# Expert order by one expert per partition inside the first gather, and the unit list one stage forward

### Which function is being tuned?

```python
def hierarchical_moe(h, w_rg, b_rg, w_re, b_re, w1, w3, w2):
    ...
    _, g_sel = lax.top_k(g_logits, 1)
    ...
    top_l, top_i = lax.top_k(e_in, TOPK_IN_GROUP)
    wts = jax.nn.softmax(top_l, axis=-1) * jnp.take_along_axis(p_group, g_sel, axis=1)
    eid = g_sel * EXPERTS_PER_GROUP + top_i
    y = grouped_expert_ffn(xt, eid.reshape(-1), wts.reshape(-1), w1, w3, w2)
# per expert e: (silu(x @ w1[e]) * (x @ w3[e])) @ w2[e]; w1, w3 are 1024 x 256, w2 is 256 x 1024
```

### What does the change do?

Order: KEY (token count of each expert, with its index as tie-break) is one row. Before, every partition compared all 32x32 pairs in operations 1024 wide. After, TensorE turns the row into a column (two one-column products between the second and third part of the first gather), VectorE compares 32 keys with 32 experts on 32 partitions, and two more small products give the list as a row and the positions on every partition. TensorE waits for the order before step 0. ScalarE, instead of VectorE, evacuates the first gather. The destinations move from inside step 0 to before it, and the unit list from after step 0 to inside it, where it also has fewer wide operations. The late load moves from ScalarE's queue to SyncE's, ahead of all sorted loads.

```diff
             slot_weight wsel_ready over_moved warm""".split()
@@ -292,6 +292,13 @@
         RB_O32 = 20 + 9 * 2 + 2 * 8 + 8 * 16 + 64
         RB = ro(320)
         ORD = ro(1300)
+        ov = carver(ORD, 1300)
+        PAIRWISE = ov(NE * NE).rearrange("p (a b) -> p a b", a=NE)
+        KEY, POS, BASE, CAPS, CNT, NUN, UBASE = (ov(NE) for _ in range(7))
+        COLS = ov(2)
+        LF = ov(NE + 1 + MAX_UNITS)
+        assert ov.used() <= 1300
+        PLACES, COLUMNS, KEY_ROW = PAIRWISE, COLS, KEY[0:1, :]
 
         vv = carver(VEC[:, :], 258)
         PAR = vv(NROWS)
@@ -528,6 +535,8 @@
             for i in range(RING, FIRST_SORTED):
                 freed(i)
                 load_expert(i, LOADS[i][0])
+            sp.wait_ge(s.over_ready, 1)
+            load_expert(LATE, LOADS[LATE][0])
             sp.wait_ge(s.order_ready, 1)
             expert = {}
             for i in range(FIRST_SORTED, len(LOADS)):
@@ -766,11 +775,13 @@
                         nc.scalar.activation(y_part(WH, pair, half), bank[2 + half][:, :], ACT.Copy,
                                              scale=WS[:, pair:pair + 1]).then_inc(s.y_hi, 1)
 
-            step(0)
-            act.wait_ge(s.over_ready, 1)
-            position, kind, _ = LOADS[LATE]
-            act.dma_start(ring_slot(LATE), (e_gate, e_up, e_down)[kind][position]).then_inc(exp_in[LATE], 16)
-            for n in range(1, STEPS):
+            act.wait_ge(s.norm2_in, 16)
+            for b in range(4):
+                act.wait_ge(s.gather_ps, b + 1)
+                for k in (2 * b, 2 * b + 1):
+                    nc.scalar.activation(M[:, k * T:(k + 1) * T], bank[4 + b][:, (k % 2) * T:(k % 2 + 1) * T], ACT.Copy,
+                                         scale=G2[:, k:k + 1]).then_inc(s.xe_ready, 1)
+            for n in range(STEPS):
                 step(n)
             count = act.value_load(LIST[0:1, NE:NE + 1], min_val=0, max_val=MAX_OVER)
             with act.If(count > 0):
@@ -1149,11 +1160,6 @@
                 ins.then_inc(s.order_chain, 1)
                 dve.wait_ge(s.order_chain, oc[0])
 
-            ov = carver(ORD, 1300)
-            PAIRWISE = ov(NE * NE).rearrange("p (a b) -> p a b", a=NE)
-            KEY, POS, BASE, CAPS, CNT, NUN, UBASE = (ov(NE) for _ in range(7))
-            LF = ov(NE + 1 + MAX_UNITS)
-            assert ov.used() <= 1300
             DT = EALL.rearrange("p t g e -> p t (g e)")
             DT2 = RB[:, RB_O32:RB_O32 + TT * NE].rearrange("p (t e) -> p t e", t=TT)
             index = tab("iota")[:, 0:NE]
@@ -1175,15 +1181,21 @@
 
             def expert_order():
 
+                some = slice(0, NE)
                 olink(V.scalar_tensor_tensor(KEY, index, -1.0 / 64, CNT, ALU.mult, ALU.add))
-                olink(V.tensor_scalar(KEY[:, 0:STATIC], below(STATIC), -1000.0, -92000.0, ALU.mult, ALU.add))
-                olink(V.tensor_tensor(PAIRWISE, across(KEY), down_to(KEY), ALU.is_gt))
-                olink(V.reduce_sum(POS, PAIRWISE, AXX))
-
-                olink(V.tensor_tensor(PAIRWISE, across(POS), down_to(index), ALU.is_equal))
-                olink(V.tensor_tensor(PAIRWISE, PAIRWISE, across(index), ALU.mult))
-                olink(V.reduce_sum(LF[:, 0:NE], PAIRWISE, AXX))
-                V.tensor_copy(LIST[0:1, 0:NE], LF[0:1, 0:NE]).then_inc(s.order_ready, 1)
+                V.tensor_scalar(KEY[:, 0:STATIC], below(STATIC), -1000.0, -92000.0, ALU.mult, ALU.add).then_inc(s.key_ready, 1)
+                dve.wait_ge(s.columns_ps, 1)
+                olink(V.tensor_copy(COLS[some, :], S0[some, 64:66]))
+                olink(V.tensor_scalar(PAIRWISE[some, 0, :], KEY[some, :], COLS[some, 0:1], None, ALU.is_gt))
+                olink(V.reduce_sum(POS[some, 0:1], PAIRWISE[some, 0, :], AXX))
+                V.tensor_scalar(PAIRWISE[some, 1, :], index[some, :], POS[some, 0:1], None, ALU.is_equal)\
+                    .then_inc(s.places_ready, 1)
+                V.tensor_scalar(PAIRWISE[some, 2, :], ident[some, some], POS[some, 0:1], None, ALU.mult)\
+                    .then_inc(s.places_ready, 1)
+                dve.wait_ge(s.places_ready, 2)
+                dve.wait_ge(s.rows_ps, 1)
+                V.tensor_copy(LIST[0:1, 0:NE], S0[0:1, 96:96 + NE]).then_inc(s.order_ready, 1)
+                olink(V.tensor_copy(POS, S0[:, 128:128 + NE]))
 
             def choice_sum(dst, values):
 
@@ -1226,14 +1238,11 @@
                 olink(V.tensor_tensor(DT, DT, tokens(KEY), ALU.add))
                 choice_sum(OVER, DT)
 
-                few = PAIRWISE[:, 0:MAX_UNITS, :]
-                later = PAIRWISE[:, MAX_UNITS:2 * MAX_UNITS, :]
+                done = PAIRWISE[:, 0:MAX_UNITS, :]
                 unit = tab("iota")[:, 0:MAX_UNITS].unsqueeze(2).to_broadcast([P, MAX_UNITS, NE])
-                olink(V.tensor_tensor(few, unit, UBASE.unsqueeze(1).to_broadcast([P, MAX_UNITS, NE]), ALU.is_ge))
-                olink(V.tensor_tensor(later, unit, POS.unsqueeze(1).to_broadcast([P, MAX_UNITS, NE]), ALU.is_ge))
-                olink(V.tensor_tensor(few, few, later, ALU.subtract))
-                olink(V.tensor_tensor(few, few, index.unsqueeze(1).to_broadcast([P, MAX_UNITS, NE]), ALU.mult))
-                olink(V.reduce_sum(LF[:, NE + 1:NE + 1 + MAX_UNITS], few, AXX))
+                olink(V.tensor_tensor(done, unit, POS.unsqueeze(1).to_broadcast([P, MAX_UNITS, NE]), ALU.is_ge))
+                olink(V.reduce_sum(LF[:, NE + 1:NE + 1 + MAX_UNITS], done, AXX))
+                olink(V.tensor_scalar(LF[:, NE + 1:NE + 1 + MAX_UNITS], LF[:, NE + 1:NE + 1 + MAX_UNITS], NE - 1.0, None, ALU.min))
                 olink(V.scalar_tensor_tensor(KEY[:, 0:MAX_OVER], tab("iota")[:, 0:MAX_OVER], 2.0,
                                              POS[:, NE - 1:NE].to_broadcast([P, MAX_OVER]), ALU.mult, ALU.is_lt))
                 olink(V.reduce_sum(LF[:, NE:NE + 1], KEY[:, 0:MAX_OVER], AXX))
@@ -1352,18 +1361,18 @@
 
             quad(0)
             counts()
+            expert_order()
             router_weights()
             weigh_quad(0)
-            for b in range(4):
-                take_gathered(0, b, bank[4 + b])
+            destinations()
+            dve.wait_ge(s.xe_ready, KD)
             dve.drain().then_inc(s.o_free, 2)
-            expert_order()
+
             def select_last_static():
                 select_quad(1)
-                destinations()
+                overflow_list()
 
             step(0, select_last_static, add_previous=False)
-            overflow_list()
             for n in range(1, STEPS):
                 step(n, (lambda: select_sorted(n + 1)) if n + 1 < STEPS else None)
             add_outputs(STEPS - 1)
@@ -1806,9 +1815,18 @@
                 down(n, 1, 1)
 
             pe.wait_ge(s.hs_split, TT)
-            for b in range(4):
-                gather_part(0, b, bank[4 + b])
-            pe.wait_ge(s.counts_sb, 1)
+            gather_part(0, 0, bank[4])
+            gather_part(0, 1, bank[5])
+            pe.wait_ge(s.key_ready, 1)
+            mm(S0[0:NE, 64:65], KEY_ROW, ones_mat[0:1, 0:1], start=True, stop=True)
+            mm(S0[0:NE, 65:66], tab("iota", slice(0, 1))[:, 0:NE], ones_mat[0:1, 0:1], start=True, stop=True)\
+                .then_inc(s.columns_ps, 1)
+            gather_part(0, 2, bank[6])
+            gather_part(0, 3, bank[7])
+            pe.wait_ge(s.places_ready, 2)
+            mm(S0[0:1, 96:96 + NE], COLUMNS[0:NE, 1:2], PLACES[0:NE, 1, :], start=True, stop=True)
+            mm(S0[:, 128:128 + NE], ones_mat[0:NE, :], PLACES[0:NE, 2, :], start=True, stop=True).then_inc(s.rows_ps, 1)
+            pe.wait_ge(s.order_ready, 1)
             for n in range(STEPS):
                 step(n)
             scatter(STEPS - 1)
```

More of the change, by code:

```diff
@@ L153, in trunk_kernel @@
             tile_done h_ready wr_ready h_sq h_root h_rstd hs_hi hs_split hst_ps hst_sb_act hst_sb_dve logits_ps router_exp
-            rank_ps total_ps counts_sb sel_ready gather_ps xe_ready order_ready over_ready
+            rank_ps total_ps counts_sb sel_ready gather_ps xe_ready key_ready columns_ps places_ready rows_ps order_ready over_ready
             wselt_ps selt_sb hid_ps hid_t hid_ready hidt_ps hidt_sb y_ps y_hi y_split o_ps o_free
```

### What did one profiled run look like?

One profiled execution on the slowest core, in us unless ns is written; L12 is line 12 of the kernel. 1 busy time (PEld: TensorE's weight loads), 2 busy tenths in 40 slices (PEclk: granted clock), 3 DMA queues, 4 the chain that ended last, 5 costly groups with the idle time before them and its releaser, 6 DMA issues.

```text
span 504.1 us, 7327 instructions
## 1 busy us (share of the span) xinstructions
PE 444.6 (88%) x2851; PEld 317.1 (63%) x2851; DVE 290.2 (58%) x597; ACT 153.5 (30%) x274; POOL 4.7 (1%) x15
## 2 busy tenths in 40 slices
PE   3999999999999999999949897799959999959184
PEld 3999889779899999998746253254324354514022
DVE  3669658668787548456379777353532544614115
ACT  6563446434644335435350110100110111000004
POOL 3000000000000000000000000000000000000000
PEclk9999999999999999999968999699998999979698
DMA  8893456686745458841780899689999999999952
GB/s 294 208 288 109 143 189 214 245 293 214 246 127 161 153 178 283 292 139 41 293 374 0 360 421 422 244 355 378 418 422 421 420 421 422 420 422 419 422 242 86
DMA packets 53591, 141.13 MB, mean 280 GB/s; under 512 B 8396, under 2 KB 39347, under 8 KB 41267
## 3 DMA queue, kind: packets, MB, share of 16 engines
q1 hardware_dynamic: 53122, 139.52, 73.5%
q10 hardware_dynamic: 432, 1.12, 0.6%
HBM read 139.58 MB, written 1.05 MB: 279 GB/s over the span
## 4 chain that ended last, share of the span: by engine, by line
PE 70%; DMA 15%; DVE 7%; SPq 4%; issue 2%; ACT 2%; DVEq 0%; ACTq 0%
PE bank L1719 11%; PE bank L1414 9%; PE bank L1415 9%; PE bank L1416 9%; PE bank L1756 6%; PE bank L1620 5%; DMA scratch<-in_w_exp_up 5%; DMA part_words<-in_w_exp_up 4%; DMA expert_slots<-in_w_exp_up 4%; SPq L468 3%; PE bank L1781 2%; PE bank L1473 2%; PE bank L1688 2%; DMA expert_slots<-in_w_in 1%; PE bank L1400 1%
## 5 line engine op out<-in xcount | busy, mean ns | idle before, releaser
L1414 PE MATMUL bank<-act_hi,w_parts 128*128 128x256 f32 x384 | 112.6, 293 | 1.0 <-DVE act_lo L819 1.0
L1719 PE MATMUL bank<-expert_slots,merged_t 128*64 128x512 f32 (+1 forms) x352 | 90.2, 631 | 21.4 <-DMA expert_slots<-in_w_exp_up 10.7
L1415 PE MATMUL bank<-act_hi,w_parts 128*128 128x256 f32 x384 | 108.7, 283 | 0.0
L1416 PE MATMUL bank<-act_lo,w_parts 128*128 128x256 f32 x384 | 108.7, 283 | 0.0
L812 DVE TENSOR_TENSOR w_parts<-expert_slots,w_parts 128x1024 fp32r<-128x1024 f32 (+4 forms) x63 | 72.0, 1169 | 18.7 <-ACT w_parts L602 18.6
L1414 PEld LDWEIGHTS bank<-act_hi,w_parts 128*128 128x128 f32 x384 | 73.8, 192 | 3.2 <-issue 1.5
L1415 PEld LDWEIGHTS bank<-act_hi,w_parts 128*128 128x128 f32 x384 | 73.4, 191 | 0.6 <-issue 0.2
L1416 PEld LDWEIGHTS bank<-act_lo,w_parts 128*128 128x128 f32 x384 | 73.4, 191 | 0.0
L602 ACT ACTIVATE w_parts<-expert_slots 128x1024 fp32r<-128x1024 f32 (+4 forms) x63 | 62.1, 1020 | 25.4 <-issue 11.6
L1719 PEld LDWEIGHTS bank<-expert_slots,merged_t 128*64 128x64 f32 (+1 forms) x352 | 27.2, 130 | 67.2 <-issue 66.8
L1719 PE MATMUL bank<-scratch,merged_t 128*32 128x512 f32 (+1 forms) x96 | 46.2, 638 | 0.0
(11 more groups left out here) (270 smaller groups left out, 651.9 us busy)
## 6 DMA issues: line engine op xcount, KB each, us to landing
expert_slots<-in_w_exp_gate SPq DMA_DIRECT2D x22, 1024.0 KB, 10.3
expert_slots<-in_w_exp_up SPq DMA_DIRECT2D x22, 1024.0 KB, 12.2
expert_slots<-in_w_exp_down SPq DMA_DIRECT2D x22, 1024.0 KB, 22.3
expert_slots<-in_w_gate SPq DMA_DIRECT2D x16, 1024.0 KB, 5.7
expert_slots<-in_w_in SPq DMA_DIRECT2D x8, 1024.0 KB, 7.2
scratch<-in_w_exp_down SPq DMA_DIRECT2D x7, 1024.0 KB, 22.5
scratch<-in_w_exp_gate SPq DMA_DIRECT2D x6, 1024.0 KB, 16.4
scratch<-in_w_exp_up SPq DMA_DIRECT2D x6, 1024.0 KB, 18.0
```

Source lines behind the costliest of these rows:

```text
L1414: mm(dst, wh, xh, start=first, stop=False)
L1415: mm(dst, wl, xh, start=False, stop=False)
L1416: return mm(dst, wh, xl, start=False, stop=last)
L1719: ins = mm(bank[pair][at:at + width, :], x, wide(LOAD_OF[position, 0] % RING // 2, k), start=(k == 0), stop=(k == KD - 1), skip_group_chec ...
```

### How fast was the old version?

| what | us |
|---|---|
| median of three runs | 508.57 (506.78 to 509.16) |
| the profiled execution, its own time | 505.97 |
| its span in the trace | 504.1 |
| TensorE busy | 444.6 (88% of the span) |
| VectorE busy | 290.2 (58%) |
| ScalarE busy | 153.5 (30%) |
| bytes moved by DMA | 141.13 MB, mean 280 GB/s |
| first gather on TensorE, first start | 264.62 |
| order of the experts in LIST (line 1186), start | 278.35 |
| down product of step 1 starts in the chain that ended last | 318.86 |

### Did it help?

| | before | after |
|---|---|---|
| median, in the comparison of the two | 508.87 us (4 runs, 506.78 to 512.51) | 500.94 us (4 runs, 499.39 to 501.58) |
| the profiled execution, its own time | 505.97 us | 501.45 us |
| its span in the trace | 504.1 us | 499.4 us |

The account below looks back on a forecast made before the run. The prediction saw two alternating limits: TensorE's slot releases gating SyncE's refills, and transfers at about 421 GB/s. Its terms, 8.6 - 1.9 - 2.5, gave about 4.2 us gained, hence 504.4 us, range 501.8 to 507.4 us.

Parts of the forecast that it names:

- The main cause: Step 1's down product: the late weight, sent after the unit list, holds its slots until 325.27 us, idling transfers around 318-324 us.
- The release of the slots: Down product needing the late weight: frees its slots near 320.6 us instead of 325.27 us.
- The size of the hole: Expert weight transfers: about 7 us of idle time closed, plus a further hole of about 1 us; together 8.6 us.
- The late start of step 0: TensorE waits for the order: first hidden product at 272.4 us instead of 270.50 us, refilling 1.9 us later.
- The delay of VectorE in step 0: Destinations ahead of the first activation make step 0 some 2 us later; the 6.3 us list delays the second by 3.6 us.
- The hold of the sorted loads: SyncE holds sorted loads for the list until near 296 us; earlier loads run dry near 294.5 us: 2.5 us hole.
- the rule behind it: Transfers until the tail: one started earlier, or a hole closed, comes back nearly whole at the end, at about 421 GB/s.
- The way to a slower kernel: VectorE delays over 8 us, list after 300 us, SyncE's hold starves transfers: about 511 us; chance 0.07 slower by over 0.5%.

### Why was the prediction right in its mechanism, and which terms of its sum were off?

The prediction was 504.4 us with a range of 501.8 to 507.4 us: a gain of 4.2 us from a start of 508.57 us. It had the direction and the main mechanism, and too small a size; the measured median of 500.94 us lies 0.9 us under the range.

- **The main cause was named and holds.** The kernel before had a hole in its weight loads, which the prediction put at 318 to 324 us; by the slices of the trace it lies at 321 to 327 us. One 1 MB weight, the down weight of step 1's first expert, could be sent for only when the unit list was done at 309.6 us, because its slot was the list's scratch; it landed at 318.8 us, the product that needed it freed its slots at 325.27 us, and so long SyncE could not refill the ring. With the list ready at 295.65 us the slots come free at 319.15 us. In the changed kernel with ScalarE sending for that weight and no load held for the list, sending for it at 311.31 us in place of 295.79 us raised the time from 501.34 to 508.28 us; in the old kernel, letting the product read the next expert's weight in its place, so that it did not wait, lowered the time from 506.15 to 502.49 us. The second is the cleaner size of the wait, 3.7 us between the medians (2.9 to 6.6 us by the interval): in the first the transfers also had less to do ahead of the wait.
- **The release of the slots.** Forecast near 320.6 us, measured 319.15 us; the forecast had step 0 start 1.9 us later, which this trace does not show.
- **The size of the hole.** Forecast: 8.6 us of lost transfer time, all closed. Measured in windows of the old kernel: 5.2 us at 318 to 327 us, 2.2 us at 327 to 335 us and 1.2 us from 335 to 370 us, where the rate is 398 and 412 GB/s; in the new one every window there has 419 GB/s or more. The size was right; that all of it comes back at the end was not (below).
- **The late start of step 0.** Forecast: the first hidden product 1.9 us later, at 272.4 us, and refilling with it. In the trace of the new kernel it starts at 270.45 us, in the old at 270.50 us; counted from the first gather's start that is 6.55 us in place of 5.88 us, so 0.7 us. In four further kernels with the new order it took 6.9 to 7.7 us, that is 1.0 to 1.8 us more than in the old kernel. So the estimate was a little high, and the trace of the new kernel shows none of it by luck: its first gather starts 0.7 us earlier, and the clock rises 2.9 us after that start, in place of 4.4 us, which shortens the gather.
- **The delay of VectorE in step 0.** Forecast: step 0 some 2 us later, the list done near 296 us, and the second activation 3.6 us later. Measured: the first activation only 0.3 us later (278.77 us, in place of 278.45 us), the list done at 295.65 us, and the second activation at 295.57 us in place of 292.57 us, so 3.0 us. The list took the 6.3 us that were forecast; it has three wide operations less (two in place of five), where the prediction counted two less. A part that was not foreseen: TensorE is idle for 2.17 us ahead of its first transposes of step 0 (before: 1.77 us), and in this trace the first eight matmuls of the down product then take 3.46 us in place of 1.94 us, at the lower clock. In four other kernels with the same 2.17 us they took 3.15, 3.61, 3.63 and 1.94 us.
- **The hold of the sorted loads is the term that was mis-sized.** Forecast: SyncE's wait for the list opens a new hole of 2.5 us, and that comes off the gain in full. The hole came, and is larger (4.0 us of mean transfer time), but sending for the late weight from ScalarE, so that SyncE held nothing and the hole closed, brought nothing that could be measured (501.34 us, against 500.94 us, four runs each). The step that failed is the rule behind it, that a transfer started later comes back nearly whole at the end. An estimate from the traces: the last group of hidden products starts at 477.72 us before, at 471.83 us in the changed kernel (5.9 us earlier), and at 472.66 us where the new hole was closed but refilling began 1.6 us later (5.1 us earlier). If the late start of refilling comes back in full, closing the old hole was worth 5.1 + 1.6 = 6.7 us out of 8.6, and the new one cost 6.7 - 5.9 = 0.8 us out of 4.0; if it does not, closing was worth less, from 5.1 us up, and the new hole cost still less. This rests on one execution each, the last of them the slowest of its four. The forecast had 8.6 - 2.5 - 1.9 = 4.2 us; the traces have 6.7 - 0.8 - 0.0 = 5.9 us, with 0.0 for the late start by the luck told above; the medians have 5.7 us (against 506.66) to 7.9 us (against 508.87).
- **What the parts do alone.** The cheap order with the list in its old place took 509.17 us and the list forward without the cheap order 505.69 us, where the kernel before took 506.66 us. Neither gains beyond the noise; together they do. The prediction treated them as one sum, which was right: the first makes room for the second. The list forward alone also kept its longer form, so the two parts are not cleanly apart.
- **The way to a slower kernel** (the list after 300 us, the loads starved) did not happen with both parts. It is what the list forward without the cheap order came near: the list ended at 300.2 us and the transfers were slow for three slices of 3 us (11, 0 and 177 GB/s), which cancelled the gain but did not turn it.

TensorE's clock had a share that the prediction left out. Eight matmuls of 128 x 512 took 3.68 us after the 3.34 us wait for the late weight, and 1.94 us in the new kernel without it. The wait is not what lowered the clock in the old kernel: the granted clock was at 0.50 from 314 us on, after TensorE had been idle for 3.24 us behind VectorE's list, and it stayed there until 323 us. The Trainium skill states the two levels (TensorE: Matmul & The Clock Gate, Part 1: an idle array is given 1.2 GHz, a busy one 2.4 GHz); the traces agree, with 0.50 behind these idle stretches before and 1.00 in the new kernel, which has neither. With only the wait for the weight gone from the old kernel the eight matmuls took 2.40 us, so 1.3 of the 1.7 us went with the wait. A wait can also lower the clock by itself: where only the weight was late, and VectorE had no list to do there, the granted clock was 1.00 until the wait of 4.95 us, fell to its lower level in it, and the eight matmuls took 3.40 us. So a wait on the path can cost more than its length.

### What carries over to other kernels?

When a buffer is lent out as scratch, the load that has to wait for its return is a deadline: look up who needs that load, and when, before choosing where the scratch work stands. Here the wait for one load of 96 cost 3.7 us, and sending for it 15 us late cost 6.9 us. A release of slots that comes late shows as a hole in the transfers some microseconds afterwards, and the instruction that waits just ahead of the hole names the cause. Here that wait stands under the word "issue", with which the profile says that it shows nothing waited for, and the load was found by its landing time. Do not count a hole in the mean transfer rate as lost time in full, and do not expect its closing to pay in full: put the load back early and late, and measure.

### What did the runs show that was not expected?

- **The moment at which the clock rises differs from run to run, and moves all that follows.** The first gather is the same 32 matmuls in every kernel here, and starts on an array at the lower clock. Its matmuls turned from 0.41 us into 0.28 us ones 2.9 us after its start in the trace of the changed kernel, 4.4 us in that of before and 5.8 us in that of the kernel in which ScalarE sends for the late weight and nothing is held. That is for the most part why the refill starts at 279.21 us in the last and at 277.58 us in the changed kernel; 0.5 of these 1.6 us are a later start of the gather. The Trainium skill says that the moment of the rise differs between runs of one kernel (TensorE: Matmul & The Clock Gate, Part 1); the traces, of different kernels with the same matmuls, agree in that. The Trainium skill puts the spread at 0.5 us either way; from 2.9 to 5.8 us is more, and here the measured numbers decide. One trace of each kernel can therefore be off by over a microsecond here, and only the repeated runs decide about so little.
- **One transfer engine of sixteen can end 3 us after the others** (share 0.06 from 479 to 482 us, in the kernel in which nothing is held and the hole at 294 us is closed). In that trace nothing waited for it: the last down product waited for VectorE. Whether it is the same engine each time, and how the idle time of a hole is spread over the engines, is not in these profiles and stays open.
